# Output projections five slots behind their tile, output weights one piece per slot, and rotation tables multiplied out on GpSimd, in a hybrid retention and sliding-window attention layer

**Trace summary.** The page is one execution under the profiler, slowest core; times in us unless marked ns, Lnnn a source line. Parts: engine busy times, 40 slices in busy tenths (PEclk is TensorE's granted clock), DMA queues, the critical chain, the costliest instruction groups (busy, mean ns, idle before and its releaser), DMA issues.

```text
span 295.2 us, 7105 instructions; the slowest of 8 cores (291.2 to 295.2 us)
## 1 busy us (share of the span) xinstructions
PE 265.2 (90%) x1742; PEld 130.3 (44%) x1742; DVE 183.9 (62%) x551; ACT 195.1 (66%) x380; POOL 171.3 (58%) x191
## 2 busy tenths in 40 slices
PE   0788889964699999999999999999999999899995
PEld 0633455431154545454454535354545454344352
DVE  1526895353297484748483948485757567768681
ACT  3972668629345768586777768585865659787651
POOL 2037834855483847575757575756665567646730
PEclk9999999997769999999999999999999999999999
DMA  6999999999989958767795958595535443353413
GB/s 172 294 314 322 310 299 322 230 264 230 263 150 284 214 142 186 167 173 190 158 206 148 215 122 232 102 229 130 165 80 143 115 105 98 113 162 117 128 53 144
DMA packets 62983, 55.30 MB, mean 187 GB/s; under 512 B 44288, under 2 KB 46432, under 8 KB 62944
## 3 DMA queue, kind: packets, MB, share of 16 engines
q1 hardware_dynamic: 61888, 53.80, 69.9%
q0 software_dynamic: 1056, 1.05, 2.4%
HBM read 37.14 MB, written 8.39 MB: 154 GB/s over the span
## 4 chain that ended last, share of the span: by engine, by line
PE 67%; DMA 11%; SPq 8%; issue 5%; DVE 4%; POOL 2%; ACT 2%; DVEq 0%; ACTq 0%; POOLq 0%
PE p_b L490 38%; PE p_b L715 18%; DMA s_rt<-rope 11%; SPq L372 4%; PE p_b L584 3%; SPq L388 2%; PE p_b L670 1%; PE p_b L673 1%; POOL s_Pbf L1312 1%; PE p_b L620 1%; PE p_b L652 1%; PE p_b L648 1%; SPq L347 1%; PE p_b L634 1%; DVE s_Pbf L1101 1%
## 5 line engine op out<-in xcount | busy, mean ns | idle before, releaser
L490 PE MATMUL p_b<-s_w_in_bf,s_xT 128*128 128x512 bf16 (+1 forms) x680 | 149.7, 368 | 6.4 <-DVE s_t L1042 2.8
L490 PEld LDWEIGHTS p_b<-s_w_in_bf,s_xT 128*128 128x128 bf16 x680 | 62.8, 99 | 68.5 <-issue 17.8
L715 PE MATMUL p_b<-s_w_out_bf,s_mT 128*128 128x512 bf16 x256 | 57.9, 379 | 0.1
L1312 POOL TENSOR_TENSOR s_Pbf<-s_Pff,s_EBc 128x512 bf16<-128x512 f32 x32 | 39.9, 1267 | 22.7 <-ACT s_Pff L912 22.6
L1321 POOL TENSOR_TENSOR s_mixed<-s_ys,s_gates 128x512 bf16<-128x512 f32 x16 | 20.3, 1269 | 41.5 <-ACT s_gates L890 40.0
L912 ACT ACTIVATE s_Pff<-p_b,s_mtmp 128x512 f32<-128x512 f32 x54 | 35.4, 685 | 11.2 <-POOL s_Pbf L1312 10.7
L715 PEld LDWEIGHTS p_b<-s_w_out_bf,s_mT 128*128 128x128 bf16 x256 | 24.7, 98 | 30.0 <-issue 0.9
L1080 DVE TENSOR_TENSOR s_sT<-p_b,s_par 128x256 bf16<-128x256 f32 x32 | 12.1, 419 | 29.7 <-PE p_b L620 29.7
L1154 DVE TENSOR_TENSOR s_xr<-p_b,s_xr 128x512 f32<-128x512 f32 x32 | 22.0, 689 | 11.2 <-PE p_b L715 10.6
L912 ACT ACT_TABLE_LOAD x11 | 14.1, 1283 | 21.8 <-PE p_b L584 21.8
L1312 POOL TENSOR_TENSOR s_Pbf<-s_Pff,s_EBp 128x512 bf16<-128x512 f32 x22 | 27.8, 1287 | 0.0
(11 more groups left out here) (118 smaller groups left out, 385.7 us busy)
## 6 DMA issues: line engine op xcount, KB each, us to landing
s_xs<-x SPq DMA_DIRECT2D x16, 512.0 KB, 5.1
s_xr<-x SPq DMA_DIRECT2D x16, 512.0 KB, 5.1
out<-s_xr SPq DMA_DIRECT2D x32, 256.0 KB, 2.3
s_st<-w_in SPq DMA_DIRECT2D x8, 512.0 KB, 14.4
s_rt<-rope SPq DMA_DIRECT2D x16, 256.0 KB, 5.6
s_xr<-w_in SPq DMA_DIRECT2D x6, 512.0 KB, 14.1
s_w_out_bf<-w_in SPq DMA_DIRECT2D x4, 512.0 KB, 13.3
s_st<-w_out SPq DMA_DIRECT2D x4, 512.0 KB, 11.0
```

The costliest lines, as they stand in the source:

```text
L490: ins = pe.matmul(out[:, 0:n], xT[t % NXT][:, c, :], w_in_bf[:, c, c0:c0 + n], start=c == 0, stop=c == 7)
L715: ins = pe.matmul(b_out(t)[hf][:, :], mT[t % 2][:, c, :], w_out_bf[:, c, hf * 512:(hf + 1) * 512], start=first and c == chunks[0], stop=la ...
L1312: pool.tensor_tensor(Pbf[2 * g + which][:, :], p_buffer(t, which, g), EB[:, g * 4:(g + 1) * 4, :].rearrange("p h i -> p (h i)"), ALU.mult) ...
```

**Timings so far.**

- device time, median of 3 (lowest, highest): 297.63 us (296.12, 328.57)
- span of the profiled execution, slowest core (all eight): 295.2 us (291.2 to 295.2)
- PE (matmul) busy: 265.2 us, 90%
- VectorE (DVE) busy: 183.9 us, 62%
- ScalarE (ACT) busy: 195.1 us, 66%
- GpSimd (POOL) busy: 171.3 us, 58%
- DMA moved: 55.30 MB, mean 187 GB/s
- mean granted clock of TensorE, slowest core: 0.976

**Reference program.**

```python
h = rms_norm(x, norm_w)
rq, rk, rv, rg, sq, sk, sv, sg = split(h @ w_in)      # 256,256,512,512,512,128,128,512
rq, rk = rotary(rq), rotary(rk)                       # cos/sin of position
ro = retention(rq, rk, rv)                            # chunks of 128, state 64x128, 4 heads
ro = group_norm(ro) * ret_norm_w * silu(rg)
so = sliding_window_attention(sq, sk, sv, q_norm_w, k_norm_w, sinks, rel_bias)  # window 128
so = so * silu(sg)
x = x + concat([ro, so]) @ w_out
```

**Patch.** Slot t now computes the output of tile t-5 (slots 5 to 11), two outputs in each of slots 12 to 14, and the outputs of tiles 13, 14 and 15 behind slot 15. `mT` gets six buffers, four of them laid over two weight-staging tiles. The four pieces of the output weights are loaded and cast one per slot in slots 0 to 3, and GpSimd issues the transfers for the lower half at the end of slots 0 and 1. The rotation table is loaded in compact form (32 cosines, 32 sines and 8 scales per row, for 4 and then 12 tiles), and GpSimd multiplies it out to 128x512 per tile, one tile ahead. The filler matmuls (`keep_busy`) before the last output are gone.

```diff
@@ -29,9 +29,13 @@
 ACT_X = 5
 
 TAIL = NT - LEAD
+LAG = 5
+NMT = 6
 NXS = 4
 NXR = 3
 NXT = 7
+
+ROPE_W = 72
 
 P_NW, P_RW, P_QW, P_KW, P_SK, P_RB, P_ID, P_MC, P_N = 0, 8, 16, 80, 144, 152, 408, 536, 664
...
+LATE_SLOTS = (0, 1, 2, 3, 4, 5, 6, 9, 0, 1, 0, 1)
 
...
-    c["rope"] = rope.reshape(SEQ, 512).astype(np.float32)
+    rope = np.concatenate([np.cos(ang), np.sin(ang), s], axis=1).reshape(NT, 128, ROPE_W)
+    c["rope"] = np.ascontiguousarray(rope.transpose(1, 0, 2).reshape(128, NT * ROPE_W).astype(np.float32))
     return c
...
+
+def outs_of(t):
+
+    if t < LAG:
+        return []
+    if t < TAIL:
+        return [t - LAG]
+    return [2 * t - 17, 2 * t - 16]
+
+
+assert [u for t in range(NT) for u in outs_of(t)] == list(range(NT - 1))
+
+
+def out_slot(u):
+
+    return [t for t in range(NT) if u in outs_of(t)][0]
 
...
+        for i in (2, 3):
+            both = st[i][:, :].bitcast(BF16).rearrange("p (a c n) -> p a c n", a=2, c=8)
+            mT += [both[:, 0, :, :], both[:, 1, :, :]]
 
         rot_a, rot_b = [t1[:, :], mT_f32[0]], [t2[:, :], mT_f32[1]]
         sq_q, sq_k = [sqj[:, 0:512], mT_f32[0]], [sqj[:, 512:640], mT_f32[1][:, 0:128]]
...
-        def b_out(t):
-            if t + 1 == NT:
+        def b_out(u):
+            if u == NT - 2:
                 return L_END
-            return L_O if t + 1 >= TAIL else B_O
+            return L_O if u >= TAIL - LAG else B_O
...
+            def load_rope(part):
+                lo, hi = ((0, LEAD), (LEAD, NT))[part]
+                sp.dma_start(out=rope[:, lo * ROPE_W:hi * ROPE_W],
+                             in_=rope_d[:, lo * ROPE_W:hi * ROPE_W]).then_inc(drope[part], 16)
 
...
                 sp.wait_ge(g_mr, t + 1)
-                if t > 1:
-                    sp.wait_ge(p_o, 2 * t - 2)
-                sp.dma_start_transpose(out=mT[t % 2][:, 0:4, :], in_=mixed[:, 0:512]).then_inc(d_mTr, 16)
+                if t >= NMT:
+                    sp.wait_ge(p_o, 2 * (t - NMT) + 2)
+                sp.dma_start_transpose(out=mT[t % NMT][:, 0:4, :], in_=mixed[:, 0:512]).then_inc(d_mTr, 16)
 
...
             load_piece(qk[0])
+            load_rope(0)
             load_x(2)
             load_piece(qk[1])
             load_piece(qk[2])
             load_x(3)
-            load_rot(0)
             load_piece(qk[3])
-            load_rot(1)
             load_w(0, C_SQ)
-            load_rot(2)
-            load_rot(3)
             load_x(4)
+            load_rope(1)
             load_w(0, C_SKV)
             load_w(0, C_V)
             load_x(5)
             load_w(0, C_RG)
-            load_rot(4)
             load_w(0, C_SG)
             turn_x(LEAD + 1)
-            load_w(1, 0)
             load_x(6)
-            load_w(1, 512)
-            load_xr(0)
-            load_rot(5)
+            w_out = pieces_of(1, 0) + pieces_of(1, 512)
             for t in range(NT):
                 f = t + LEAD
                 if 0 < t <= TAIL:
                     turn_swa(t - 1)
                 if t + 7 < NT:
                     load_x(t + 7)
-                if t + 6 < NT:
-                    load_rot(t + 6)
-                if t + 1 < NT:
-                    load_xr(t + 1)
+                if LAG - 2 <= t < TAIL:
+                    load_xr(t - LAG + 2)
+                if TAIL <= t < NT - 1:
+                    load_xr(2 * t - 15)
                 if f < NT:
                     turn_qk(f)
                 if f + 2 < NT:
                     turn_x(f + 2)
+                if t < 4:
+                    load_piece(w_out[t])
                 if TAIL <= t < NT - 1:
+                    store(outs_of(t)[0], 0)
+                    store(outs_of(t)[0], 1)
                     turn_swa(t)
-                if t > 0:
-                    store(t - 1, 0)
+                if LAG <= t < NT - 1:
+                    store(outs_of(t)[-1], 0)
                 if t < NT - 1:
                     turn_ret(t)
                 if f < NT:
                     turn_qn(f)
-                if t > 0:
-                    store(t - 1, 1)
+                if LAG <= t < NT - 1:
+                    store(outs_of(t)[-1], 1)
+                if TAIL <= t < NT - 1:
+                    load_xr(2 * t - 14)
+            load_xr(NT - 1)
+            store(NT - 3, 0)
+            store(NT - 3, 1)
+            store(NT - 2, 0)
+            store(NT - 2, 1)
             store(NT - 1, 0)
             store(NT - 1, 1)
...
+            def out_part(u, hf):
+
+                if u < TAIL - LAG and hf == 0:
+                    pe.wait_ge(a_p, n_scores(out_slot(u) + 1))
+                if u < TAIL - LAG and hf == 1:
+                    pe.wait_ge(v_sT, 2 * out_slot(u) + 2)
+                if TAIL - LAG <= u < NT - 2:
+                    t = out_slot(u)
+                    if u == outs_of(t)[0] and hf == 0:
+                        pe.wait_ge(a_gr, t + 1)
+                    if u == outs_of(t)[0] and hf == 1:
+                        pe.wait_ge(a_gs, t + 1)
+                    if u == outs_of(t)[1]:
+                        pe.wait_ge(v_ot, 2 * (u - 1) + hf + 1)
+                if u == NT - 2:
+                    pe.wait_ge(v_sT, 2 * NT)
+                if u == NT - 1:
+                    pe.wait_ge(v_ot, 2 * (NT - 3) + hf + 1)
+                for c in range(8):
+                    if u == 0 and c < 4:
                         last = [m for m in pieces_of(1, hf * 512) if PIECES[m][3] <= c][-1]
                         wait_cast(pe, last, c - PIECES[last][3])
-                    if t == 0 and c == 4:
+                    if u == 0 and c == 4:
                         pe.wait_ge(dwo[hf], 16)
-                    if t + 1 < NT and c == 0:
-                        pe.wait_ge(d_mTr, 16 * (t + 1))
-                    if t + 1 < NT and c == 4:
-                        pe.wait_ge(d_mTs, 16 * (t + 1))
-                    if t + 1 == NT and c == 4:
-                        pe.wait_ge(a_mT, 1)
-                    if t + 1 == NT and c == 0:
+                    if u + 1 < NT and c == 0:
+                        pe.wait_ge(d_mTr, 16 * (u + 1))
+                    if u + 1 < NT and c == 4:
+                        pe.wait_ge(d_mTs, 16 * (u + 1))
+                    if u + 1 == NT and c == 0:
                         pe.wait_ge(a_mT, 2)
-                    ins = pe.matmul(b_out(t)[hf][:, :], mT[t % 2][:, c, :], w_out_bf[:, c, hf * 512:(hf + 1) * 512],
-                                    start=first and c == chunks[0], stop=last_one and c == chunks[-1])
-                if last_one:
-                    ins.then_inc(p_o, 1)
+                    ins = pe.matmul(b_out(u)[hf][:, :], mT[u % NMT][:, c, :], w_out_bf[:, c, hf * 512:(hf + 1) * 512],
+                                    start=c == 0, stop=c == 7)
+                ins.then_inc(p_o, 1)
+
+            def output(u):
+                out_part(u, 0)
+                out_part(u, 1)
 
 
...
-                    out_part(t - 1, 0, ALL)
-                    out_part(t - 1, 1, ALL)
+                for u in outs_of(t):
+                    output(u)
...
                 if t + 1 < NT:
                     scores_cur(t + 1)
-                out_part(t - 1, 0, ALL)
-                out_part(t - 1, 1, ALL)
-
-            pe.wait_ge(v_sT, 2 * NT)
-            keep_busy(L_END[0], 5)
+                    output(outs_of(t)[1])
+
+            output(NT - 3)
             transpose_mixed(0)
-            keep_busy(L_END[0], 3)
             transpose_mixed(1)
-            out_part(NT - 1, 0, UPPER)
-            out_part(NT - 1, 1, UPPER)
-            out_part(NT - 1, 0, LOWER)
-            out_part(NT - 1, 1, LOWER)
+            output(NT - 2)
...
-                dve.wait_ge(drt[f % 4], 16 * (f // 4 + 1))
+                dve.wait_ge(g_rt, f + 1)
                 if f > 1:
                     dve.wait_ge(g_qkr, 2 * f - 2 if f < LEAD else 2 * f)
...
+            w_out = pieces_of(1, 0) + pieces_of(1, 512)
             for t in range(NT):
...
                 if f < NT:
                     rotate(f)
                 mask_ret(t)
-                if t == 1:
-                    for n in pieces_of(1, 0) + pieces_of(1, 512):
...
                     sum_k(f)
                 if t < TAIL:
                     normalize(t)
+                if LAG <= t < TAIL:
+                    residual(t - LAG, 0)
                 if 0 < t < TAIL:
-                    residual(t - 1, 0)
                     scale_qk(f)
-                    residual(t - 1, 1)
+                if LAG <= t < TAIL:
+                    residual(t - LAG, 1)
+                if TAIL <= t < NT - 1:
+                    residual(outs_of(t)[0], 0)
+                    residual(outs_of(t)[0], 1)
                 denominators(t, 0)
                 denominators(t, 1)
-                if TAIL <= t < NT - 1:
-                    residual(t - 1, 0)
-                if t + 1 == NT:
+                if t >= TAIL:
                     normalize(t)
                 mix_swa(t, 0)
                 mix_swa(t, 1)
```

(121 more changed lines are left out.)

**Forecast.** Prediction: transfers bound the kernel around slot 1, PE from about 100 us on. 297.6 - 14 (slot 1) + 4.5 (slots 1 to 4) - 1 (end) + 0.5 (front) is about 287.5; predicted 287 us, range 280 to 294.

**After the run.** The kernel now needs 2.6% more time.

The changed kernel takes 304.78 us (median; 303.52 to 305.0 us), the kernel before 297.47 us in the same comparison: a ratio of 1.026, 95% interval 1.023 to 1.029. It is slower, where 287 us was forecast.

What follows compares the result with a forecast made beforehand.

Steps and rivals of the forecast that it cites:

- Slot 1 gives back nearly all of its excess: Slot 1, 30 us against a steady 15.3: of 14.7 us of waiting and low clock, nearly all returns, minus 14.
- Slots 1 to 4 take 12.8 us each without their output: Slots 1 to 4, each losing a 3.6 us output: 12.8 us per slot, not PE's floor of 11.7; plus 4.5.
- The pieces of the output weights, one per slot, cost under 1 us of GpSimd: Slots 1 to 4: a cast adds under 1 us to GpSimd's 9.82 per slot, about 12 with a table.
- A table is 1.27 us of GpSimd, and fits: Each rotation table adds about 1.27 us to GpSimd; in slots 5 to 11 its 11.1 us fit.
- Slots 5 to 11 stay at 15.3 us: Slots 5 to 11: length unchanged at 15.3 us, since GpSimd's 11.1 us fit.
- At the end, 14.4 us more, less 1: Slots 12 to 14 and end: four outputs (14.4 us) return; idle time and filler give minus 4 at best, minus 1 net.
- The front: Before slot 1: smaller table saves transfers, but four multiplications on GpSimd sit between its casts; plus 0.5 us.
- The strongest way to no gain: Waits among ScalarE, GpSimd and VectorE keep slots 1 to 4 at 15.3 us; outputs repaid at end (14.4); near 297.

**Why the prediction was wrong.**

**Main cause of the result.** Two things, and runs show each. First, each piece of the output weights was requested in the slot that cast it, behind GpSimd's work of that slot: requesting it one slot earlier, and nothing else, brought the kernel from 2.6% slower than before to level (ratio 1.0005, interval 0.9973 to 1.0037), and the four slots without output from 71.4 to 63.0 us on the slowest cores. Second, which is why it is only level and not faster, the outputs were taken out of slots where PE's work did not set the length any more: 64 filler matmuls (13.8 us) put in their place changed neither these slots (63.4 against 63.0 us) nor the time (ratio 0.9983). The same outputs cost 11.1 us at the end, where PE is nearly full. With the compact table alone, and outputs and output weights as before, the kernel took 293.1 and 295.3 us, beside 299.2 us with the outputs moved and the pieces early: the move, with the pieces one per slot, loses some 5 us, about what the table gains.

Point by point:

- *Slot 1 gives back nearly all of its excess.* Right in direction, with a size that missed. It took 28.3 us, and 21.3 after the change; with the early request 17.1, against the 12.8 us forecast for it.
- *Slots 1 to 4 take 12.8 us each without their output.* This is the step that failed. It added up the busy time of each engine (GpSimd 12, ScalarE 11, PE 11.7 us) and took the largest plus a bit. They took 17.8 us on average, 71.4 us where 51.2 us were forecast, 20.2 us too many. Of these, 8.4 us are the late request (71.4 to 63.0 us when it alone was moved; 5.4 us in the median of the cores). About 2.9 us go with PE's clock, which fell to 0.91 and 0.89 of full in slots that began behind gaps of 1.72 and 2.25 us: with VectorE's scaling ahead of its normalization, and so two shorter gaps, the slots ran at 1.00 and took 60.1 us in sum. The remaining 8.9 us are that a slot at full clock takes 14.5 us and the first one 16.6. In these slots no engine is full: PE is busy for 12.07 us, GpSimd for 11.5, ScalarE for 11.1 and VectorE for 9.1 of 14.43 us. What stands in place of the busy time is waiting in a loop: from PE to VectorE to ScalarE to VectorE and back to PE, through the PSUM bank that the next q projection needs, where PE idles 2.26 us. With the scaling ahead this wait was 1.56 us and one of 0.9 us for the mixing of the attention took its place, at the same 14.5 us; which of the two chains sets the length stays open.
- *The pieces of the output weights, one per slot, cost under 1 us of GpSimd.* Their casts do, but the forecast never looked at when they are requested. The diff shows it: the request stands behind the transposition of the x tile that GpSimd scales in the same slot. The trace then has 5.2 to 6.7 us of transfer in a loop, 10.0 us of waiting by GpSimd and 7.1 us by VectorE.
- *A table is 1.27 us of GpSimd, and fits.* It is 1.06 us. With the table loaded from HBM instead the kernel was 1.4% slower than the changed one, and with the compact table alone in the kernel before two runs took 293.1 and 295.3 us, some 4 us less than before (298.9 us in the same comparison). So this part was right.
- *Slots 5 to 11 stay at 15.3 us.* Right: 15.3 us of matmul.
- *At the end, 14.4 us more, less 1.* Measured 11.1 us more: the outputs filled idle time and took the place of the old filler, and the eviction of the second output costs little, 0.19 us of idle time before a gate projection. Mis-sized by 2.3 us to the dark side. The front gained about 1 us (slot 1 starts at 63.3 against 64.3 us in the median of the cores) where 0.5 us of loss were put.
- *The strongest way to no gain* was named rightly: the waits among the engines keep slots 1 to 4 at 15.3 us, the outputs are paid again, and the time ends near 297. This is what the kernel with the early request does (299.2 us, level). It should have had most of the chance, and the late request came on top.

What in the profile of the kernel before could have told it: in a steady slot VectorE runs state update, statistics, sums, normalization and scaling behind the state matmuls in one go, and PE crosses this time with two projections, the attention and the output. The instructions of such a slot add up to 5.6 us of VectorE against 3.5 us of PE without the output. A PE without waits does not mean that the others have slack once PE gets shorter.

The Trainium skill, "DMA: Bandwidth & Descriptors", section "Rules for kernel authors", says: "Issue the DMA early, do compute, wait on its semaphore late". The run that moved only the request agrees, with 8.4 us in four slots.

Of the clock: eight matmuls of 512 columns that stand together took 1.89 us in full-clock slots and 3.57 us where they ran at the low clock, 2.4 and 1.2 GHz. The Trainium skill, "TensorE: Matmul & The Clock Gate", Part 1, gives 215.7 and 426.7 ns from start to start at these two levels; by it, an estimate, the seven steps among eight matmuls differ by 1.5 us, and the traces have 1.7, in which the length of the last matmul counts too.

**What to carry to other kernels.**

Work taken off a full engine gives time only as far as the next chain is shorter; measure that chain, through the bank or buffer that closes the loop, and not the busy times of the engines, before the work is moved to where the engine is full. Filler in the place of the moved work shows in one run whether it was free there. And when a load that used to stand far ahead is spread over a loop, its request must stay a full turn ahead of its use, since it then also stands behind every wait ahead of it in the requesting engine's program: here the one for GpSimd's x tile.

**What the hardware showed.**

- Behind gaps between matmuls of 1.72 and 2.25 us the granted clock fell to the lower level (0.91 and 0.89 over the slot that followed, 1.3 to 1.5 us longer for 12.07 us of work), while another slot behind a gap of 2.26 us ran at 1.00. With gaps of 1.2 to 1.6 us and of 0.9 us in turn, it stayed at 1.00 on six cores of the run with VectorE's scaling ahead of its normalization.
- Filling the gap with matmuls that nobody reads held the clock at 1.00 in all four slots, at no cost in time (298.29 us against 299.19).
- 256 KB of table per tile less in the queue was worth more than it seemed: about 2 us in the front and 3.4 us in slots 1 to 4 (3.6 in the median of the cores), for 1.06 us of GpSimd per tile.
